# Shared weight tiles for two feed-forwards, earlier weight stores and a new order between blocks in a hybrid decoder layer

## What was changed

- The gate and up tiles 7 to 21 of feed-forward 0 and feed-forward 2 (blocks 0 and 1) are interleaved, each weight tile loaded once for both. Feed-forward 2's tiles 0 to 6 stand around the projections of block 0, its down tiles beside the attention of block 0. Its activations lie in free parts of `xb[2]` and `KS`.
- Those shared tiles, and the odd tiles of feed-forward 1 and every other feed-forward of its kind, are stored at their first cast use.
- The block indicator rows beside the keys are built on GpSimd from the identity instead of loaded; the far bias of the compressed keys is a part of the key and query rows (`kce`, `qf`) instead of a second matmul.
- The first norm sums by eight matmuls instead of adds and one matmul; x of block 0 is loaded by two queues; some memsets go to GpSimd; a table is touched early (`warm`).
- Between blocks the adds of the norm go after projections, `vg`, `vn` and `vrs` are placed later, and the order of banks is another. The last `between` has feed-forward 13's last down tiles in it.

```diff
@@ which use stores a weight tile
+def casts(w):
+    if w[0] == "cw" or (w[0] in ("gate", "up", "dn") and w[1] == 1 and w[2] % 2):
+        return 1
+    if w[0] in ("gate", "up") and w[1] == 0 and w[2] >= EARLY:
+        return 1
+    return 2
...
-    if _n < (1 if _u[0] == "cw" else 2):
+    if _n < casts(weight_of(_u)):
@@ feed-forwards 0 and 2
+EARLY = 7
+def first_groups():
+    alone = [(0, f) for f in range(EARLY)]
+    both = [(n, f) for f in range(EARLY, NF) for n in (0, 2)]
+    G = first_tiles(tile_groups(alone + both))
...
+def tile_of(kind, n, f):
+    return (kind, 0 if n == 2 and f >= EARLY else n, f)
...
 def plan():
-    L = norm_steps(0)
-    A = ffn_groups(0, mid=4, post=1)
...
+    L = [("warm", 0)]
+    for k in range(8):
+        L += [("sq", 0, k), ("sum0", k)]
+    L += [("ln", 0), ("rt", 0)] + scaled(0)
+    L += merged(first_groups() + down_groups(0, post=1), [], 1) + [("beside", "projection")]
     for b in range(-1, NBLK):
         if b >= 0:
             n = FFN_IN_X[b]
+            if b == 0:
+                A = down_groups(n, post=5)
...
         elif b < 0:
-            L += merged([], proj_groups(0), 1)
+            L += merged(spread_tokens(tile_groups([(2, f) for f in range(3, EARLY)]), 0), proj_groups(0), 0.9)
@@ between
     if b < 0:
-        L += total(1) + root(1) + scaled(1)
+        A = tile_groups([(2, f) for f in range(3)])
+        A[5][1].extend(root(1))
...
+        L += total(1) + [("warm", 1)] + merged(A, [], 1)
+    elif b == 7:
...
+        A = down_groups(FFN_IN_X[7])[66:]
+        A[1][1].remove(("dr", FFN_IN_X[7], 5))
+        A[4][1].extend(root(n3))
+        A[9][1].extend(scaled(n3))
+        return L + total(n3) + [("warm", n3)] + merged(A, [], 1)
     else:
...
+        for d in range(8):
+            L += [("om", b, d)]
...
+            L += [("oa", b, d), ("sq", n3, d)]
...
     for i, j in enumerate(QK_COLS):
         L += [("pj", b + 1, j, p) for p in range(4)] + [("qsq", b + 1, j)]
-        if b >= 0 and i == 2:
-            L += root(n3)
+        if b >= 0:
+            L += [("add", n3, k) for k in ((1, 2, 3), (4, 5, 6), (7,), (), (), ())[i]]
+            if i == 3:
+                L += root(n3)
...
-    return L + [("vrs", b + 1)]
...
 def spread_tokens(A, b):
+    A[3][1].append(("vrs", b))
     for ci in range(4):
-        A[16 * ci][1].insert(0, ("vn", b, ci))
+        A[(8, 20, 34, 50)[ci] if b else 8 + 6 * ci][1].insert(0, ("vn", b, ci))
@@ banks of the feed-forward's sums
-        rings = {"A": [0, 1, 2], "S": [2, 3, 4], ...}
+        rings = {"A": [0, 1, 2, 3, 4, 5], "S": [2, 3, 4], ...}
-            rings["A"] = [0, 1] if what == "attention" else [0, 1, 2]
+            rings["A"] = [0, 1] if what == "attention" else [1, 2, 0]
@@ far bias of compressed keys
         if tile.kind == "c":
-            near = 128 - 8 * tile.c + 128 * tile.keys
-            return [(EW[:, near:near + 128], TCn[:, g, :, :])] if near >= 0 else []
+            return []
...
+        def qf(b):
...
+                v.tensor_copy(out=QS[sr, g, :, :, :]..., in_=TCq[sr]...to_broadcast([64, 4, 512]))
+        def kce(c, g):
...
+            for nt in cmp_tiles(c):
+                near = 128 - 8 * c + 128 * nt
+                if near >= 0:
+                    op = v.tensor_copy(out=kcT[g][sr, 128 * nt:128 * nt + 128], in_=EW[sr, near:near + 128])
```

More of the change, by code:

```diff
@@ L111, in _static_consts @@
     ew = np.zeros((128, 256), np.float32)
-    ew[np.arange(16), 135 - np.arange(16)] = 1.0
-    ew[32 + np.arange(16), 135 - np.arange(16)] = 1.0
-    ew[64, 136:] = 1.0
+    for base in (0, 64):
+        ew[base + 32 + np.arange(16), 135 - np.arange(16)] = 1.0
+        ew[base + 48 + np.arange(16), 135 - np.arange(16)] = 1.0
+        ew[base + 16, 136:] = 1.0
     c["c_ew"] = ew
+    c["c_mrow"] = np.full((1, 512), -8.0 * BIG, np.float32)
+    c["c_low"] = np.where(np.arange(128) % 64 >= 48, -1.0, 0.0).astype(np.float32).reshape(128, 1)
     c["c_ident"] = np.eye(128, dtype=np.float32)
@@ L192 @@
 FFN_IN_Z = {b: 2 * b + 1 for b in range(6)}
-FFN_ORDER = [0]
+EARLY = 7
+LAST_TILE = {2: EARLY - 1}
+ACT_BEFORE = {}
+_users = [0]
 for _b in range(NBLK):
-    FFN_ORDER.append(FFN_IN_X[_b])
+    if _b:
+        _users.append(FFN_IN_X[_b])
     if _b in FFN_IN_Z:
[L197 to L202, removed]
+        _users.append(FFN_IN_Z[_b])
+_users.append(15)
+ACT_BEFORE.update(zip(_users[1:], _users))
+TM_BEFORE = {15: 7}
+TM_BEFORE.update({n: b for b, n in FFN_IN_X.items() if b})
 TM_BEFORE.update({n: b + 1 for b, n in FFN_IN_Z.items()})
@@ L252, in norm_steps, with first_tiles, tile_groups @@
     return [s for k in range(8) for s in square(ni, k)] + total(ni) + root(ni) + scaled(ni)
-def ffn_groups(n, pre=None, mid=None, post=None):
+def first_tiles(A):
+    G = [(2, [(kind, 0, f, p)]) for p in range(4) for f in range(2) for kind in ("gate", "up")]
+    for f in range(2):
+        G[-1][1].extend([("th", 0, f), ("t", 0, f)])
+        if f == 0:
+            G[-1][1].append(("act", 0, 0))
+    return G + A[16:]
+def tile_groups(tiles):
     G = []
-    for f in range(NF):
+    for i, (n, f) in enumerate(tiles):
         for p in range(4):
             G.append((2, [("gate", n, f, p)]))
-            if p == 1 and f:
-                G[-1][1].append(("act", n, f - 1))
+            if p == 1 and i:
+                G[-1][1].append(("act",) + tiles[i - 1])
         G[-1][1].append(("th", n, f))
@@ L266, in ffn_groups, with down_groups @@
                 G[-1][1].append(("t", n, f))
[L267 to L276, removed]
+    G[-1][1].append(("act",) + tiles[-1])
+    return G
+def down_groups(n, mid=None, post=None):
+    G = []
     for d in range(8):
@@ L293, in ffn_groups @@
     return G
+def ffn_groups(n, pre=None, mid=None, post=None):
+    G = tile_groups([(n, f) for f in range(NF)])
+    if pre is not None:
+        for f in range(1, 5):
+            G[8 * f + 7][1].extend(square(pre, 2 * f - 2) + square(pre, 2 * f - 1))
+        G[8 * 5 + 7][1].extend(total(pre))
+        for f in range(9, 17):
+            G[8 * f + 7][1].append(("hn", pre, f - 9))
+        G.insert(8 * 7 + 8, (1, root(pre)))
+    return G + down_groups(n, mid, post)
+def first_groups():
+    alone = [(0, f) for f in range(EARLY)]
+    both = [(n, f) for f in range(EARLY, NF) for n in (0, 2)]
+    G = first_tiles(tile_groups(alone + both))
+    for f in range(1, 5):
+        G[8 * f + 7][1].extend(square(4, 2 * f - 2) + square(4, 2 * f - 1))
+    G[8 * 4 + 7][1].extend(total(4))
+    G[8 * 5 + 3][1].extend(root(4))
+    for k in range(8):
+        G[8 * 5 + 7 + 2 * k][1].append(("hn", 4, k))
+    G[64][1].append(("wst",))
+    G[72][1].append(("tab",))
+    for i in range(6):
+        G[104 + 16 * i][1].append(("tabl", i))
+    G[224][1].extend([("tabs",), ("qf", 0)])
+    return G
 def proj_groups(b):
@@ L520 @@
 PLAN = plan()
+TILE_ORDER = [s[1:] for s in PLAN if s[0] == "th"]
+TILE_AT = {t: i for i, t in enumerate(TILE_ORDER)}
+LAST_OF = {(t.c, t.g, t.kind): i for i, t in enumerate(TILES) if t.last}
+def tile_of(kind, n, f):
+    return (kind, 0 if n == 2 and f >= EARLY else n, f)
 USES = []
 for _s in PLAN:
-    if _s[0] in ("gate", "up", "pj") and _s[3] == 0:
+    if _s[0] in ("gate", "up") and _s[3] == 0:
+        if tile_of(*_s[0:3]) == _s[0:3]:
+            USES.append(_s[0:3])
+    elif _s[0] == "pj" and _s[3] == 0:
         USES.append(_s[0:3])
@@ L670, in used @@
             return S["dmm"].at(*u[1:])
+        if u[0] in ("gate", "up") and u[1] == 0 and u[2] >= EARLY:
+            return S[u[0]].at(2, u[2])
         return S[u[0]].at(*u[1:])
@@ L710, in norm_source @@
     def norm_source(ni):
-        return hF if ni % 4 in (0, 2) else hP
+        return hF if ni % 4 in (0, 2) and ni else hP
     def walk(handlers):
@@ L748, in tab, with sum0 @@
             pe.matmul(psb[bank_of["tab"]][0:8, :], lhsT=rbx, rhs=ohs, start=True, stop=True).then_inc(*S["tabmm"].up())
+        def sum0(k):
+            if k == 0:
+                claim(("ss", 0), "M", "ln", 0)
+                q.wait_ge(*S["memset"].at("ones"))
+            q.wait_ge(*S["sq"].at(0, k))
+            mm = pe.matmul(psb[bank_of["ss", 0]][:, :], lhsT=onesm[:, :], rhs=norm_source(0)[:, k, :], start=k == 0, stop=k == 7)
+            if k == 7:
+                mm.then_inc(*S["ssum"].up(0))
         def ones(ni):
             claim(("ss", ni), "M" if ni % 4 == 2 or (ni % 4 == 1 and ni > 1) else "S" if len(rings["A"]) == 2 else "A", "ln", ni)
-            if ni == 0:
-                q.wait_ge(*S["memset"].at("ones"))
             q.wait_ge(*S["add"].at(ni, 7))
@@ L764, in gate @@
                 q.wait_ge(*S["h"].at(ni, k))
-                mm = pe.matmul(psb[bank_of["gate", n, f]][:, :], lhsT=wt[:, k, :], rhs=hF[:, k, :], start=k == 0, stop=k == 7)
+                mm = pe.matmul(psb[bank_of["gate", n, f]][:, :], lhsT=wt[:, k, :], rhs=norm_source(ni)[:, k, :], start=k == 0, stop=k == 7)
             if p == 3:
@@ L787, in dn @@
```

(50 more changed lines are left out.)

193 lines of the change are left out of this document (117 added, 76 removed).

## The program it belongs to

```python
x = x + 0.5 * swiglu(rms_norm(x, g1), w_gate1, w_up1, w_down1)      # 1024 -> 2816 -> 1024
h = rms_norm(x, g_mix)
z_a, q, k_c, v_c, k_s, v_s, k_w, v_w, g = split(h @ w_in)
y_a = gmlp_mixer(gelu(z_a), ...)          # causal 128 x 128 matrix in each chunk, 8 heads of 64
y_b = nsa_mixer(q, k_c, v_c, k_s, v_s, k_w, v_w, g, ...)
      # 8 heads of 64 in 2 groups; compressed keys (32 long, stride 16, an MLP),
      # the 16 best blocks of 64 keys, a window of 512; a T5 bias by distance; gated sum
x = x + concat(y_a, y_b) @ w_out
x = x + 0.5 * swiglu(rms_norm(x, g2), w_gate2, w_up2, w_down2)
x = rms_norm(x, g_final)
```

## Where the time went without the edit

| what | value |
|---|---|
| three timed runs | 3408.9 us, 3086.3 us, 3448.78 us (median 3408.9 us) |
| the profiled execution, its own time | 3086.28 us |
| its span, slowest core (7) | 3084.7 us |
| spans of the 8 cores | 3062.9 to 3084.7 us |
| mean granted TensorE clock of core 7 | 0.984 |
| TensorE busy | 2893.0 us (94%) |
| VectorE, ScalarE, GpSimd busy | 1366.7 us (44%), 1557.0 us (50%), 322.9 us (10%) |
| GpSimd's DMA queue (casts and stores) | 154.04 MB, 24.4% of 16 engines' span |
| SyncE's DMA queue | 275.11 MB, 29.8% |
| chain that ended last | PE 75%, DMA 12%, ACT 5%, issue 3%, DVE 3% |

### Profiler output for the unedited kernel

How to read it: one execution, slowest core, us unless ns; L and a number is a source line. 1 busy time by engine, 2 the same in 40 slices (tenths; PEclk the granted TensorE clock), 3 DMA queues, 4 the chain that set the end, 5 groups by cost and what they waited for, 6 DMA issues and landing times.

```text
span 3084.7 us, 58276 instructions; the slowest of 8 cores (3062.9 to 3084.7 us)
## 1 busy us (share of the span) xinstructions
PE 2893.0 (94%) x19040; PEld 1409.0 (46%) x19040; DVE 1366.7 (44%) x2888; ACT 1557.0 (50%) x2806; POOL 322.9 (10%) x607
## 2 busy tenths in 40 slices
PE   5978989999889999999999999999999999999997
PEld 2434434444334544455444554445544555455533
DVE  4434353445335554553535435344353542543253
ACT  1242252445225552366525765267752688579831
POOL 2324423011340100000000100001000000000000
PEclk9989999999999999999999999999999999999999
DMA  9999989647895444534353434534245332432244
GB/s 165 153 181 218 220 165 166 154 158 177 173 220 163 151 130 137 155 111 130 122 178 117 137 91 142 167 98 136 87 136 170 99 101 79 140 100 60 73 144 126
DMA packets 224268, 434.01 MB, mean 141 GB/s; under 512 B 29251, under 2 KB 49475, under 8 KB 222828
## 3 DMA queue, kind: packets, MB, share of 16 engines
q1 hardware_dynamic: 152268, 275.11, 29.8%
q0 software_dynamic: 69424, 154.04, 24.4%
q10 hardware_dynamic: 2288, 1.13, 0.3%
HBM read 454.61 MB, written 60.36 MB: 167 GB/s over the span
## 4 chain that ended last, share of the span: by engine, by line
PE 75%; DMA 12%; ACT 5%; issue 3%; DVE 3%; POOL 1%; SPq 0%; DVEq 0%; ACTq 0%; POOLq 0%
PE psb L788 17%; PE psb L765 17%; PE psb L775 17%; PE psb L917 10%; PE psb L943 6%; PE psb L802 3%; DMA scr_wu<-W 3%; DMA scr_wg<-W 3%; PE psb L919 2%; DMA scr_wd<-W 2%; PE psb L969 2%; DMA W<-w 1%; DMA scr_w<-W 1%; DMA W<-wd 1%; DMA W<-wg 1%
## 5 line engine op out<-in xcount | busy, mean ns | idle before, releaser
L1120 ACT ACTIVATE PT<-psb 128x512 bf16<-128x512 f32 x1452 | 827.0, 598 | 417.2 <-PE psb L919 207.2
L765 PE MATMUL psb<-hF,W 128*128 128x512 bf16 x2816 | 762.6, 384 | 36.7 <-ACT gates L1082 14.0
L775 PE MATMUL psb<-hF,W 128*128 128x512 bf16 x2816 | 754.7, 382 | 4.3 <-DMA W<-wu 3.4
L788 PE MATMUL psb<-actT,W 128*128 128x512 bf16 x2816 | 710.9, 380 | 14.6 <-DMA W<-wd 14.0
L1216 DVE SCALAR_TENSOR_TENSOR th<-th,psb 128x512 f32<-128x512 f32 x352 | 242.0, 688 | 664.6 <-ACT th L1029 664.4
L1029 ACT ACTIVATE th<-psb 128x512 f32<-128x512 f32 x352 | 210.2, 597 | 605.8 <-PE psb L765 599.4
L917 PE MATMUL psb<-QS,KS 128*128 128x512 bf16 x1056 | 396.5, 379 | 1.0 <-ACT PT L1120 0.9
L765 PEld LDWEIGHTS psb<-hF,W 128*128 128x128 bf16 x2816 | 256.7, 98 | 303.4 <-issue 67.8
L775 PEld LDWEIGHTS psb<-hF,W 128*128 128x128 bf16 x2816 | 258.7, 98 | 262.4 <-issue 22.3
L943 PEld LDWEIGHTS psb<-Vs,PT 128*128 128x128 bf16 x4224 | 265.6, 98 | 240.9 <-issue 8.5
L788 PEld LDWEIGHTS psb<-actT,W 128*128 128x128 bf16 x2816 | 251.6, 98 | 260.5 <-issue 31.7
(11 more groups left out here) (165 smaller groups left out, 2432.5 us busy)
## 6 DMA issues: line engine op xcount, KB each, us to landing
W<-scr_wg SPq DMA_DIRECT2D x264, 256.0 KB, 2.8
W<-scr_wu SPq DMA_DIRECT2D x264, 256.0 KB, 2.9
W<-scr_wd SPq DMA_DIRECT2D x192, 256.0 KB, 2.7
W<-wg POOLq DMA_DIRECT2D x88, 256.0 KB, 10.0
W<-wu POOLq DMA_DIRECT2D x88, 256.0 KB, 10.2
W<-scr_wd SPq DMA_DIRECT2D x96, 192.0 KB, 2.4
W<-scr_wfm SPq DMA_DIRECT2D x72, 256.0 KB, 5.3
W<-wd POOLq DMA_DIRECT2D x64, 256.0 KB, 10.3
```

The costliest lines, as they stand in the source:

```text
L765: mm = pe.matmul(psb[bank_of["gate", n, f]][:, :], lhsT=wt[:, k, :], rhs=hF[:, k, :], start=k == 0, stop=k == 7)
L775: mm = pe.matmul(psb[bank_of["up", n, f]][:, :], lhsT=wt[:, k, :], rhs=hF[:, k, :], start=k == 0, stop=k == 7)
L788: mm = pe.matmul(psb[bank_of["dn", n, d]][:, :], lhsT=wt[:, f - 8 * s, :], rhs=actT[:, f, :], start=f == 0, stop=f == NF - 1)
L1120: act.activation(out=PT[t % 6][:, :], in_=psb[bank_of["sc", t]][:, :], func=AF.Exp, scale=0.125).then_inc(*S["ex"].up(t))
```

## Measured

Faster: a run takes 3.1% less time than it did.

| what | before | after |
|---|---|---|
| four timed runs each, the lowest | 3086.3 us | 2989.95 us |
| the profiled execution's span, slowest core (7 in both) | 3084.7 us | 2994.2 us |
| mean granted TensorE clock, core 7 | 0.984 | 0.992 |
| TensorE busy | 2893.0 us | 2854.5 us |
| TensorE idle (span less busy) | 191.7 us | 139.7 us |

The ratio of the times is 0.9694, with a 95% interval of 0.9671 to 0.9717: the changed kernel is 3.1% faster, some 94 us.

A forecast was written before the change was run, and what follows sets the result against it. The prediction took TensorE to bound the kernel nearly everywhere, with weight casts and seams between blocks leaving idle time. Its terms summed to 93 us, 85 kept: 3000 us against 3086 us, range 2960 to 3055 us.

The forecast's parts named there:

- the six terms of the sum: Gains forecast for shared tiles, early stores, start, waits between blocks, removed matmuls and end: 93 us, of which 85 kept.
- the two windows of the first terms: 300 to 400 us and 800 to 900 us, where TensorE idled 9.5 and 20 us at DMA shares 1.06 and 1.03.
- The first stretch: First 400 us: sharing 30 gate and up tiles removes 30 cast loads, 25 us won, clock cost of gaps included.
- The odd tiles stored early: Around 850 us: storing the second feed-forward's odd tiles early takes out 34 casts, 15 us won.
- The start: Before the first statistics matmul: x on two queues, no seven adds, memsets on GpSimd give back about 10 us.
- The seams: Between blocks: 18 us of the waits for gates and window keys go, and some 7 us of smaller waits.
- The second matmuls: Far keys' bias folded into key rows: 66 matmuls removed, 14 us at 0.215 us each where TensorE is full.
- The end: End of the kernel: a gain of perhaps 4 us.
- 192 us of idle is all that any new order can take: Whole span: 3085 us less 2893 us TensorE busy leaves 192 us idle as the most a new order can win.
- The slower side: Block 0's attention exposes exponentials and VectorE steps, early x load delays weights: 110 us lost, 3110 us; slower 0.04.

## Review

### Why the total came out close and the terms did not

**The size.** I forecast 3000 us against the 3086 us of the profiled execution, a ratio of 0.972; the profiled executions' spans are 3084.7 and 2994.2 us, and the ratio of the times is 0.9694 (0.9671 to 0.9717). That the total came so close is luck in part: of the six terms of the sum four were mis-sized, two costs were missing altogether, and the errors cancel. (The clock that I gave for the two windows of the first terms, 0.95 and 0.97, was also misread: the rows have 0.97 and 0.96.)

**The main cause** is DMA work taken out of the stretches that it bounded, and table loads and waits taken out of the seams, the steps between one block and the next. Fewer cast loads before block 0's output projection: with each shared tile loaded twice the kernel took 28.7 us more. A better order at the seams: with the old order put back it took 29.3 us more. The odd tiles of the second feed-forward stored early: with them stored late it took 10.8 us more, net. Each of the three is known to about 9 us. With all three undone together the kernel stands at a ratio of 0.9947 to the kernel before, so they carry about 78 of the 94 us.

**The first stretch: this step failed, and it is the largest miss.** I gave 10 us to the start and 25 us to the sharing, 35 us before block 0's output projection. That stretch shrank by 17.9 us (376.4 to 358.5, mean of four cores). The sharing itself is worth 28.7 us, close to the 25 forecast. What I put at nothing is the cost of the new order of the first blocks: with each tile loaded twice the stretch is 387.0 us, 10.6 more than before, although the start is some 5 us earlier, so the order costs about 15 us. (Single cores scatter by about 20 us in this stretch; the mean of all eight is 12.4 us more.) From 100 to 150 us the kernel before casts only, at 162 GB/s, and does 232 matmuls; the new order without sharing moves 179 GB/s there and does 171. That the stores of these tiles, which now fall into this time instead of beside the projections and the attention, are the reason is read from these numbers and was not tested by itself.

**The odd tiles stored early: this step failed.** I priced only the 34 casts that leave the stretch around 850 us, 15 us, and no store anywhere. From block 1's output projection to block 2's the kernel gained 25.0 us by them, and from block 0's to block 1's it lost 16.6 us to stores that used to come later. The net of 10.8 us by the time cannot be told from my 15, but both sides were larger than my term, and the price was missing. It shows in TensorE's waits between block 0's output projection and block 1's, here of the changed kernel from 377 to 717 us:

```profile
PE psb L861 <- DMA W<-wg: 6.7, 8, 1.7
PE psb L899 <- DMA W<-wfm: 5.7, 5, 1.6
PE psb L885 <- DMA W<-wd: 5.5, 7, 1.5
PE psb L872 <- DMA W<-wu: 4.2, 4, 1.3
```

These are 22 us of waiting for cast weights (us in total, times, longest). The kernel before has one such wait there, from 400 to 733 us:

```profile
PE psb L788 <- DMA W<-wd: 1.3, 2, 0.7
```

**The start: this step failed.** I gave 10 us to x on two queues, sums without adds and memsets moved to GpSimd. The first gate matmul starts at 24.7 us and not 29.5: 4.8 us. The last parts of x reach ScalarE at 18.4 us against 17.9 us before, so the second queue did not bring x sooner as a whole; it brought two of its eight parts by 12.2 us. The last of the eight squares ends at 21.6 us and not 23.5, 1.9 us earlier, because two squares are done while the rest of x is on its way and because the table load (1.28 us) no longer stands behind x. Rows of the kernel before and then of the changed one:

```profile
17.90 1.28 ACT L1014 ACT_TABLE_LOAD   x1 [17.90 <-DMA xb<-xT]
...
26.48 0.59 PE L755 MATMUL psb<-hF,onesm 128*128 128x512 bf16 x1 [26.48 <-DVE hF L1197]
```

```profile
5.15 1.28 ACT L1088 ACT_TABLE_LOAD   x1 [5.15 <-DVE csrc L1285]
...
18.37 3.23 ACT L1129 ACTIVATE hP<-xb 128x512 bf16<-128x512 f32 x6 [5.00 <-DMA xb<-xT]
```

The other 2.9 us are the chain of seven adds on VectorE, 20.5 to 26.3 us, which eight matmuls under the squares replaced. The parts of the new start were not undone one by one.

**The seams: size right, cause unnamed.** I forecast that TensorE's waits for the gates and the window keys and some smaller ones would go, 25 us; they went, and the old order put back cost 29.3 us. The reason is finer than "reordered". ScalarE computed gelu, then ln and exp, then the tanh of the gates and the next gelu, and loaded its table of functions three times within 6 us; moving the first gelu behind the last logarithm leaves one load of 1.28 us. Two loads are 2.6 us for each of 7 seams, 18 us. With only this gelu and the statistics of the gating values put back to their old places the kernel took about 17 us more (18.5 by the mean of four cores), and the wait for the window keys came back at 12.3 us. The Trainium skill, in "ScalarE: Activation LUTs", section "Table sets: the hidden batching unit", says to group calls by table set and not by function, and by that rule the trace agrees: natural logarithm and exponential follow one another here with no load between them. Its section "What ACT_TABLE_LOAD costs" gives about 1283 ns for the load and 1380 ns of drain for each switch; the load is 1.28 us in this trace, but the next activation starts 0.02 us behind it and no drain can be seen, so the measured 1.28 us decides.

**The second matmuls: this step failed.** 66 matmuls at the 0.215 us that they take where TensorE is full made 14 us. With such matmuls put back the kernel took 6 us more by the mean of four cores and 2 us more by its one time. TensorE's busy time did grow by 13.5 us, but its idle time fell by 7.6 us: I had taken TensorE for full throughout, and about half of what such a matmul takes was time that it waited anyway.

**The end: too small.** I gave 4 us. From block 6's output projection to the end the kernel is 13.3 us shorter; putting the old order of the seams back returns 3.0 of them and the second matmuls 0.8, which leaves some 9 us for the last down tiles that now cover the norm of block 7. TensorE's two waits there of 3.7 and 2.5 us for the norm are gone. No run isolates this part.

**"192 us of idle is all that any new order can take" was wrong.** Of the 90.5 us that core 7's span lost, 52.0 are idle time and 38.5 are busy time, which an order can change too. The mean granted clock rose from 0.984 to 0.992, and 0.8% of 2893 us are 23.5 us (an estimate); the 66 matmuls are about the other 14. The clock was 0.90 from 50 to 100 us in the kernel before, where TensorE idled 5.5 us of 50, and 1.00 in the changed one, where it idled 1.4. Core 7 before and then after:

```profile
50.00:100.00 50.00, 44.52 (x188) 18.44 (x187) 16.94 (x25) 7.74 (x13) 14.24 (x27) 0.90 1.04 160
```

```profile
50.00:100.00 50.00, 48.56 (x222) 21.24 (x221) 25.88 (x40) 12.65 (x19) 18.20 (x35) 1.00 1.04 195
200.00:250.00 50.00, 40.12 (x180) 18.10 (x179) 20.92 (x33) 28.64 (x55) 11.72 (x22) 0.86 1.05 197
```

(The columns are the length, the busy time of TensorE, its weight loads, VectorE, ScalarE and GpSimd, then the clock, the DMA share and GB/s.) A mean of 0.90 is a stretch mostly at 2.4 GHz with a part at 1.2 GHz, so a gap after which the clock falls costs twice, as idle time and as slower matmuls. The changed kernel still pays this from 200 to 250 us, at 9.9 us of idle time and a clock of 0.86. The Trainium skill, in "TensorE: Matmul & The Clock Gate", section "What's actually happening", says that the array is throttled by default and that activity releases it; the windows from 50 to 100 us agree. The share of idle time alone does not settle it here: with each shared tile loaded twice TensorE idled 10.8 us from 100 to 150 us, in 15 waits of 1.9 us at most, and the clock stayed at 1.00. In the kernel before, the idle time from 50 to 100 us is one wait of 5.5 us.

**The slower side.** I had feared that block 0's attention, with only down tiles beside it, would stretch. The time up to its output projection is shorter, TensorE waits under 5 us there for attention's steps, and the first gate matmul comes earlier in spite of the early load of x. The weak place is ahead of this attention: from 200 to 300 us, in the projections of block 0, the changed kernel idles 21.5 us, 9.7 of them for the projections' own cast weights. How much of what the new order costs lies there was not tried.

### What to carry to other kernels

Where loads bound one stretch and compute the next, price every moved transfer twice, where it leaves and where it lands; here stores one stretch earlier gave back 16.6 of 25.0 us. A seam of a few microseconds that repeats is read best from the engine that all others wait for: three table loads within 6 us on ScalarE explained a wait of 12.3 us that the profile named after VectorE. Before an instruction is priced at its own length, look for waits near it that would take it in. And a sum that comes out right says little about its terms: undo the parts one at a time, and compare stretch by stretch.

### What the hardware showed that I had not expected

Stores and cast loads compete for the same share: with both, the DMA share stood at 1.03 to 1.06 at 216 to 231 GB/s and TensorE idled 29.4 of 150 us; with half of the casts gone the share was 0.87 from 850 to 900 us at 232 GB/s, more than the 218 GB/s that the full engines moved, and TensorE idled 7.7 us of the 150. How busy the engines are does not follow from the GB/s: per byte that these count, a cast load costs them more than a load of a stored tile. A part of that is in the count: a cast tile stands there with the 256 KB that land. In the kernel before, HBM reads are 454.61 MB, while all packets less the 60.36 MB written are 373.7 MB; the 81 MB between them are about the size of all cast tiles once more (83 MB, an estimate from the list of DMA issues), as they would be if each is read as float32. Second, 66 matmuls of 512 columns added to a kernel that TensorE bounds cost 2 to 6 us and not 14, although its busy time grew by 13.5 us. Third, an activation starts 0.02 us behind a table load of 1.28 us, so at these seams a change of table costs ScalarE the load and nothing more.
